# Forgetting decode of a two-layer hybrid step: four key and four value buffers in place of two and two, five groups loaded during attention

## What was changed

The forgetting decode gets four key and four value buffers, one for each group of a sequence. Three of the new places lie in the turned input `xT`, which no phase reads between the projection and the output part, and one among the weights in `W[0]`; two of the four 512-column places of the fifth blocks move from `W[0]` to the rest of `xT`. Key groups 0, 1 and 2 and value groups 0 and 2 of the first sequence are issued ahead of the decode. A load into a buffer waits for the same group of the sequence before. The last two groups of values, in place of three, go into key buffers. The stick-breaking decode keeps its buffers and its waits. The next weights, `out0`, now wait for the last use of the value buffer in `W[0]` too. The diff, cut to its core (left out are the semaphores' declarations and the lines that only put the kind of decode into `kT_d`):

```diff
@@ -221,7 +221,11 @@
-LAST_VALUES = {(SEQS - 2, 3): (0, 0), (SEQS - 1, 0): (1, 0), (SEQS - 1, 3): (0, 1)}
+LAST_VALUES = {"sb": {(SEQS - 2, 3): (0, 0), (SEQS - 1, 0): (1, 0), (SEQS - 1, 3): (0, 1)},
+               "fox": {(SEQS - 1, 3): (0, 0), (SEQS - 1, 2): (1, 0)}}
+
+
+EARLY_KEYS, EARLY_VALUES = (0, 1, 2), (0, 2)
...
@@ -361,11 +365,18 @@
         spare = W[1][:].rearrange("p k n -> p (k n)")
-        ringK = [spare[:, 0:PG8 * DA], branch[:, 0:PG8 * DA]]
-        kT_d = [branch[:, PG8 * DA + n * 512:PG8 * DA + (n + 1) * 512] for n in range(5)] + \
-            [spare[:, PG8 * DA + n * 512:PG8 * DA + (n + 1) * 512] for n in range(SLOTS - 5)] + \
-            [W[0][:, g, :] for g in range(GROUPS)]
-        ringV = cut(branch, 2 * PG8 * DA, 2, PG8 * DA)
+        xT_flat = xT[:].rearrange("p k n -> p (k n)")
+        in_xT = [xT_flat[:, i * PG8 * DA:(i + 1) * PG8 * DA] for i in range(3)]
+        xT_rest = [xT_flat[:, 3 * PG8 * DA + i * 512:3 * PG8 * DA + (i + 1) * 512] for i in range(2)]
+        in_W0 = W[0][:, 2:KC, :].rearrange("p k n -> p (k n)")[:, 0:PG8 * DA]
+        in_branch = [branch[:, i * PG8 * DA:(i + 1) * PG8 * DA] for i in (0, 2, 3)]
+        ringK = {"sb": [spare[:, 0:PG8 * DA], in_branch[0]],
+                 "fox": [spare[:, 0:PG8 * DA], in_xT[0], in_xT[1], in_branch[0]]}
+        ringV = {"sb": in_branch[1:], "fox": [in_xT[2], in_branch[1], in_W0, in_branch[2]]}
+        kT_eight = [branch[:, PG8 * DA + n * 512:PG8 * DA + (n + 1) * 512] for n in range(5)] + \
+            [spare[:, PG8 * DA + n * 512:PG8 * DA + (n + 1) * 512] for n in range(SLOTS - 5)]
+        kT_d = {"sb": kT_eight + [W[0][:, g, :] for g in range(GROUPS)],
+                "fox": kT_eight + xT_rest + [W[0][:, g, :] for g in range(2)]}
         at = 4 * PG8 * DA
...
@@ -582,36 +593,46 @@
                 s = dec[kind]
-                if not (isinstance(b, int) and 4 * b + g < 2):
-
-                    sp.wait_ge(s["kt_ready"], b * 20 + 5 * (g - 1))
+                ring = ringK[kind]
+                n = g % len(ring)
+                if kind == "sb" and not (is_first(b) and g < 2):
+
+                    sp.wait_ge(s["kt_ready"], b * BLOCKS + 5 * (g - 1))
+                if kind == "fox" and not is_first(b):
+
+                    sp.wait_ge(s["kt_ready"], b * BLOCKS + 5 * (g + 1) - BLOCKS)
                 for p, pg in enumerate(page_numbers(mybir.EngineType.SP, b * PAGES + g * PG8, pages_of_group)):
-                    sp.dma_start(page_place(ringK[g % 2], p), page_of(cache, L, pg))\
-                        .then_inc(s[f"k{g % 2}"], 16)
+                    sp.dma_start(page_place(ring[n], p), page_of(cache, L, pg)).then_inc(s[f"k{n}"], 16)
...
                 sp.wait_ge(proj_ready, TILES * (8 if kind == "sb" else 12))
-                load_k(L, kind, 0, 0)
+                early = (0,) if kind == "sb" else EARLY_KEYS
+                for g in early:
+                    load_k(L, kind, 0, g)
                 sp.wait_ge(phase_sem, 4 * ((ATT_S if kind == "sb" else ATT_F) + 1))
-                for g in range(1, GROUPS):
+                for g in range(len(early), GROUPS):
                     load_k(L, kind, 0, g, PG8 - BY_ACT)
...
-                for b, g in LAST_VALUES:
-                    place, use = LAST_VALUES[b, g]
+                for b, g in LAST_VALUES[kind]:
+                    place, use = LAST_VALUES[kind][b, g]
                     if use == 0:
-                        sp.wait_ge(s["kt_ready"], (SEQS - 1) * BLOCKS + 15 + 5 * place)
+                        turned_blocks = 15 + 5 * place if kind == "sb" else 5 * (place + 1)
+                        sp.wait_ge(s["kt_ready"], (SEQS - 1) * BLOCKS + turned_blocks)
                     else:
...
                     for p, pg in enumerate(page_numbers(mybir.EngineType.SP, b * PAGES + g * PG8, PG8)):
-                        sp.dma_start(page_place(ringK[place], p), page_of(CACHE[kind][1], L, pg))\
-                            .then_inc(s[f"v_last{place}"], 16)
+                        sp.dma_start(page_place(ringK[kind][place], p), page_of(CACHE[kind][1], L, pg))\
+                            .then_inc(s[f"k{place}"], 16)
                 sp.wait_ge(s["scores_done"], SEQS * SCORES)
+                if kind == "fox":
+
+                    sp.wait_ge(s["v_used"], (SEQS - 2) * GROUPS + 3)
                 load_weights(L, "fq" if kind == "sb" else "out0")
...
@@ -757,15 +778,30 @@
+                def issue_values(kind, b, g):
+                    ring = ringV[kind]
+                    n = g % len(ring)
+                    for p, pg in enumerate(page_numbers(mybir.EngineType.Pool, b * PAGES + g * PG8, PG8)):
+                        pool.dma_start(page_place(ring[n], p), page_of(CACHE[kind][1], L, pg))\
+                            .then_inc(v_in[kind][n], 16)
+
                 def load_values(kind):
-                    cache = CACHE[kind][1]
                     def load_group(b, g, used=None):
                         await_dma(dec[kind]["v_used"], b * GROUPS + g + 1 if used is None else used)
-                        for p, pg in enumerate(page_numbers(mybir.EngineType.Pool, b * PAGES + g * PG8, PG8)):
-                            pool.dma_start(page_place(ringV[:, g % 2], p), page_of(cache, L, pg))\
-                                .then_inc(v_in[kind][g % 2], 16)
+                        issue_values(kind, b, g)
+
+                    if kind == "fox":
+                        for g in range(GROUPS):
+                            if g not in EARLY_VALUES:
+                                issue_values(kind, 0, g)
+                        with pool.Fori(1, SEQS - 1) as b:
+                            for g in range(GROUPS):
+                                load_group(b, g, b * GROUPS + g + 1 - GROUPS)
+                        for g in range(2):
+                            load_group(SEQS - 1, g, (SEQS - 2) * GROUPS + g + 1)
+                        return
...
@@ -818,6 +854,8 @@
                     await_dma(logf_in[half], 16 * (L + 1))
+                for g in EARLY_VALUES:
+                    issue_values("fox", 0, g)
                 phase_over(pool, ATT_F)
...
@@ -1106,7 +1144,8 @@
                 s = dec[kind]
-                pe.sem_inc(s["v_used"], 2)
+                if kind == "sb":
+                    pe.sem_inc(s["v_used"], 2)
                 for c, at in enumerate((0, 2 * HD, 4 * HD, HD, 3 * HD)):
...
@@ -1142,8 +1181,11 @@
                         g, kk = n // 5, n % 5
+                        ring = ringK[kind]
+                        place = g % len(ring)
                         if kk == 0:
-                            pe.wait_ge(s[f"k{g % 2}"], PG8 * 16 * (b * 2 + g // 2 + 1))
+                            times = b * 2 + g // 2 + 1 if kind == "sb" else b + 1
+                            pe.wait_ge(s[f"k{place}"], PG8 * 16 * times)
                         if not is_first(b) or n >= 2:
...
@@ -1236,13 +1278,18 @@
                         pe.wait_ge(s["o_emptied"], b + 1)
-                    if isinstance(b, int) and (b, g) in LAST_VALUES:
-
-                        place, use = LAST_VALUES[b, g]
-                        values = ringK[place]
-                        pe.wait_ge(s[f"v_last{place}"], PG8 * 16 * (use + 1))
+                    if isinstance(b, int) and (b, g) in LAST_VALUES[kind]:
+
+                        place, use = LAST_VALUES[kind][b, g]
+                        values = ringK[kind][place]
+                        key_groups = SEQS * GROUPS // len(ringK[kind])
+                        pe.wait_ge(s[f"k{place}"], PG8 * 16 * (key_groups + use + 1))
+                    elif kind == "fox":
+                        values = ringV[kind][g]
+                        per_layer = SEQS - 1 if (SEQS - 1, g) in LAST_VALUES[kind] else SEQS
+                        pe.wait_ge(v_in[kind][g], PG8 * 16 * (b + 1 + L * per_layer))
                     else:
-                        values = ringV[:, g % 2]
+                        values = ringV[kind][g % 2]
                         per_layer = SEQS * 2 - 1 - g % 2
...
@@ -1582,13 +1629,15 @@
-                    if g >= 2:
+                    if kind == "sb" and g >= 2:
...
                     numbers = page_numbers(mybir.EngineType.Activation, g * PG8 + PG8 - BY_ACT, BY_ACT)
+                    ring = ringK[kind]
+                    n = g % len(ring)
                     for p, pg in enumerate(numbers, PG8 - BY_ACT):
-                        nc.scalar.dma_start(page_place(ringK[g % 2], p), page_of(CACHE[kind][0], L, pg))\
-                            .then_inc(s[f"k{g % 2}"], 16)
+                        nc.scalar.dma_start(page_place(ring[n], p), page_of(CACHE[kind][0], L, pg))\
+                            .then_inc(s[f"k{n}"], 16)
...
@@ -1626,12 +1675,12 @@
                     take_blocks(b, (4,))
-                    if is_first(b):
+                    if is_first(b) and kind == "sb":
                         bring_keys(2)
...
                     take_blocks(b, (8, 9))
```

(20 more changed lines are left out.)

## What the kernel has to compute

```python
def forgetting_attention(q, k, v, q_pos, k_pos, c_q, c_k):
    scale = HEAD_DIM ** -0.5
    ck = jnp.transpose(c_k, (0, 2, 1))[:, :, None, :]
    def one(args):
        qb, pb, cb = args
        s = (jnp.einsum('bthd,bshd->bhts', qb, k) * scale).astype(F32)
        s = s + jnp.transpose(cb, (0, 2, 1))[..., None] - ck
        mask = k_pos[None, :] <= pb[:, None]
        p = jax.nn.softmax(jnp.where(mask, s, -jnp.inf), axis=-1)
        return jnp.einsum('bhts,bshd->bthd', p.astype(v.dtype), v)
...
# in the mixer, for the 8 sequences of new rows (5 heads of 64, PAST_LEN 4096, pages of 128 rows):
kf_all = jnp.concatenate([fox_pk.astype(kf_new.dtype), kf_new], axis=1)
vf_all = jnp.concatenate([fox_pv.astype(vf_new.dtype), vf_new], axis=1)
...
def gather_pages(pool, page_table):
    g = pool[page_table]
    return g.reshape(g.shape[0], g.shape[1] * g.shape[2], *g.shape[3:])
```

## Baseline

| | before |
|---|---|
| time, median of 3 runs | 3559.62 us (3559.24 to 3565.13) |
| profiled execution | 3577.76 us, span 3576.2 us |
| TensorE busy | 3127.4 us (87%) |
| VectorE, ScalarE, GpSimd busy | 38%, 26%, 19% |
| moved by DMA | 439.84 MB, mean 123 GB/s |
| moved from 1060 to 1175 us (forgetting attention of the first layer) | mean 5 GB/s |
| decode of the forgetting branch | about 1172 to 1503 us and 2957 to 3303 us |

### Profiler output for the unedited kernel

How to read it: one execution, slowest core, us unless ns; L and a number is a source line. 1 busy time by engine, 2 the same in 40 slices (tenths; PEclk the granted TensorE clock), 3 DMA queues, 4 the chain that set the end, 5 groups by cost and what they waited for, 6 DMA issues and landing times. The chain is left out here.

```text
span 3576.2 us, 67659 instructions
## 1 busy us (share of the span) xinstructions
PE 3127.4 (87%) x25160; PEld 1967.8 (55%) x25160; DVE 1349.4 (38%) x2894; ACT 942.4 (26%) x1740; POOL 676.4 (19%) x1218
## 2 busy tenths in 40 slices
PE   6999999888899777799989999988879987778998
PEld 4556655555666455444455566555547654554443
DVE  3225155454424544211241350645453245432221
ACT  2012233433224333111020121434332243331110
POOL 0000033244110154200000000433441102441000
PEclk9999999888899799899989999999989998988999
DMA  5011101788310498710131011027881107885102
GB/s 171 28 35 36 41 20 34 243 292 289 117 52 1 145 314 289 252 58 11 47 98 32 25 35 54 5 75 266 286 305 53 43 2 240 299 286 180 56 30 73
DMA packets 164260, 439.84 MB, mean 123 GB/s; under 512 B 48865, under 2 KB 77186, under 8 KB 163938
## 3 DMA queue, kind: packets, MB, share of 16 engines
q1 hardware_dynamic: 107554, 245.34, 20.4%
q0 software_dynamic: 54208, 184.01, 14.8%
q10 hardware_dynamic: 2304, 7.87, 0.6%
HBM read 410.41 MB, written 26.65 MB: 122 GB/s over the span
## 5 line engine op out<-in xcount | busy, mean ns | idle before, releaser
L892 PE MATMUL ps<-W,xT 128*128 128x320 f32 (+7 forms) x5120 | 1492.6, 466 | 12.2 <-DVEq L496 11.5
L892 PEld LDWEIGHTS ps<-W,xT 128*128 128x128 f32 (+1 forms) x5120 | 857.6, 184 | 582.9 <-issue 292.7
L767 POOL DMA_DIRECT2D branch<-in_cache_fox_v_dram x464 | 238.5, 514 | 598.4 <-issue 553.4
L1154 PE MATMUL ps<-C,W 128*128 128x128 f32 x1280 | 230.1, 335 | 130.8 <-DMA W<-in_cache_fox_k_dram 56.3
L767 POOL DMA_DIRECT2D branch<-in_cache_sb_v_dram x464 | 245.2, 528 | 352.2 <-issue 310.8
L1154 PEld LDWEIGHTS ps<-C,W 128*128 128x128 f32 x1280 | 176.3, 171 | 219.6 <-issue 135.4
L1033 PE MATMUL ps<-branch 64*128 64x512 f32 (+7 forms) x480 | 211.6, 569 | 43.3 <-POOLq L496 19.9
L1154 PE MATMUL ps<-C,branch 128*128 128x128 f32 x1280 | 192.3, 291 | 56.5 <-DVE branch L2132 19.7
L1255 PE MATMUL ps<-branch 128*8 128x64 f32 x9600 | 179.6, 236 | 64.5 <-DMA branch<-in_cache_sb_v_dram 28.6
L1154 PEld LDWEIGHTS ps<-C,branch 128*128 128x128 f32 x1280 | 145.0, 147 | 139.8 <-issue 72.1
L1255 PEld LDWEIGHTS ps<-branch 128*8 128x8 f32 x9600 | 156.6, 100 | 88.5 <-DMA branch<-in_cache_sb_v_dram 32.0
(11 more groups left out here) (251 smaller groups left out, 3417.7 us busy)
## 6 DMA issues: line engine op xcount, KB each, us to landing
branch<-in_cache_sb_v_dram POOLq DMA_DIRECT2D x464, 160.0 KB, 5.1
branch<-in_cache_fox_v_dram POOLq DMA_DIRECT2D x464, 160.0 KB
W<-in_cache_sb_k_dram SPq DMA_DIRECT2D x248, 160.0 KB
W<-in_cache_fox_k_dram SPq DMA_DIRECT2D x248, 160.0 KB, 3.8
branch<-in_cache_sb_k_dram SPq DMA_DIRECT2D x240, 160.0 KB, 4.9
branch<-in_cache_fox_k_dram SPq DMA_DIRECT2D x240, 160.0 KB, 4.6
W<-in_w_in_dram SPq DMA_DIRECT2D x14, 1280.0 KB, 6.3
W<-in_w_in_dram SPq DMA_DIRECT2D x9, 1536.0 KB, 7.2
```

Of the source, the lines that this page charges most:

```text
L767: pool.dma_start(page_place(ringV[:, g % 2], p), page_of(cache, L, pg))\
L892: ins = pe.matmul(out, src[:, k, t * P:t * P + R], W[W_OF[seg]][:, k, a:z], start=(k == 0), stop=(k == kc - 1), **place)
L1154: ins = pe.transpose(ps[:, n % 2, m * P:(m + 1) * P], ringK[g % 2][:, at:at + P], ident)
```

## Measured

Change in run time: -3.3%.

| | before | after |
|---|---|---|
| time, median | 3559.43 us (3557.83 to 3565.13) | 3443.69 us (3433.41 to 3446.15) |
| ratio to before, 95% interval | | 0.9667 (0.9644 to 0.9689) |
| profiled execution | 3577.76 us, span 3576.2 us | 3443.23 us, span 3441.7 us |

A forecast was written before the change was run, and what follows sets the result against it. The prediction took TensorE's order of work, with its waits for loads, to end the forgetting decodes, neither TensorE nor DMA being full. From 3559.6 us it took 68 (65 of waits, a few for the clock): 3492 us, range 3455 to 3535.

The forecast's parts named there:

- Where the change acts and what it removes: In the two forgetting decodes: TensorE's waits for loads that two buffers hold back, 86.7 us, 69.2 us of them for keys.
- How much of the waits comes back: In the two forgetting decodes: about three quarters of TensorE's 86.7 us of load waits is taken back, 65 us.
- some waits for keys would stay: In the decodes' steady state: TensorE would ask for 318 GB/s, against an estimated 350 GB/s when full; no separate size.
- waits for evacuating copies would grow: In the forgetting decodes: TensorE's waits for copies of ACT and DVE grow in place of load waits; no separate size.
- The clock: TensorE's granted clock in the forgetting decodes, 0.91 and 0.89 mid-decode, falls less often and gives "a few more" us.
- The five early groups: At the forgetting decode's start: five groups of 1.31 MB lie ready, where one did; no separate size.
- The way to the other side: In the forgetting decodes: early value loads slow keys; 69.2 us key waits grow by half, 17.5 us vanish; 3577 us; slower 0.05.

## Afterwards

### Why the kernel gained more than was forecast

**The main cause.** The forgetting decode is faster because a load into a buffer may be issued a whole sequence ahead. With the eight buffers and the five early groups kept, but each load held back until the group two before it had been used, the kernel took 3559.08 us beside 3564.49 us of the kernel before, a ratio of 0.9974 where that of the change is 0.9667. TensorE's idle time in the two decodes was 157.3 us, as against 152.0 us before and 76.9 us after the change.

**Where the change acts and what it removes** was forecast rightly: 86.7 us of TensorE's waits for key and value loads, 69.2 us of them for keys. All of those are gone after the change. The Trainium skill (Perfetto Trace Analysis, Optimization Strategy) says that a gap which repeats on the engine that should be saturated can mean that there is too little SBUF or PSUM for the next tile, the number of buffers among the reasons. The trace agrees: the 86.7 us of repeated waits vanished when the loads could run ahead in four buffers for two, with 439.84 MB moved before and after.

**How much of the waits comes back** was put at 65 us, three quarters, since TensorE would ask for 318 GB/s and some waits for keys would stay. The size was 10 us short: idle time fell by 75.1 us. One of its reasons was wrong, as not one wait for keys stayed: the transfers ran at 350 GB/s over 187 us of each decode at a share of 0.93, so about 376 GB/s when full, where the forecast had reckoned with 350 when full. The other, that waits for evacuating copies would grow, held for VectorE alone, 22.4 to 34.9 us in both layers; ScalarE's, 11.9 us for its copies of keys into `branch` before, were 10.7 us after. Waits for a row maximum of VectorE grew too, from 0.3 to 5.6 us. In all, other waits grew by about 21 us, close to the quarter that was taken off; but 9.5 us of idle time before the value products, for which the profile shows no wait, went as well, and the forecast had not counted them. Their cause stays open.

**The clock** is the step that failed. That it would fall less often was forecast rightly, but the term was given "a few more" us, 3 of the 68, with no working, and measured 35.8 us; with 35.8 in its place the same sum would have given 3459 us. TensorE's busy time in the two decodes fell from 466.9 to 431.1 us for the same 3942 products in each, as the granted clock rose from 0.89 and 0.87 to 0.94. Two runs tie that to standing still. With empty loops in TensorE's own program, 32 pauses of about 10 us and no other change, the clock of the decodes fell to 0.77 and 0.76 and the busy time rose by 50.8 us. And when loads held back as above, with every operand in its new place, brought back waits like those of before, 31.7 of the 35.8 us came back with them. The other 4.1 us are not assigned.

The Trainium skill (TensorE: Matmul & The Clock Gate, Part 1, "What's actually happening") says of the clock: "the default state is throttled, and activity releases the throttle". The trace agrees: around one pause the granted clock is 1.00, then 0.50, which are its levels of 2.4 and 1.2 GHz, and it stays at 0.50 through the first products after the pause.

A bound for the size could have been read from the profile of before. A mean clock of 0.91 and 0.89 between levels of 1.0 and 0.5 means 18% and 22% of the 235 us in the middle of each decode at half clock, 42 and 52 us. If all of that is work which takes half as long at full clock, at most 21 and 26 us come back, 47 us in both layers. For the same products TensorE's busy time fell from 181.7 to 168.7 us in the first middle and from 180.4 to 162.9 us in the second, 30.5 us together; the other 5 us of the 35.8 lie at the ends of the decodes. The bound wasn't reached because a part of the time at half clock stayed or was idle: added up over stretches of half a microsecond, TensorE was busy at half clock for about 38 and 43 us of the middles before, and for 10 and 5 us after. Half of these 66 us less is 33 us.

**The sum.** 75.1 us of idle time and 35.8 us of busy time are 110.9 us, of 115.7 us measured by the medians. The remaining 5 us are not assigned; the stick-breaking decodes, which the change leaves alone, vary by more than that from trace to trace.

**The five early groups** were counted with the gain. They carry little of it: with one group of keys loaded early, as before the change, the kernel took 3457.22 us and no wait for a DMA came back. Its ratio to the kernel before is 0.969, that of the change 0.9667, with intervals that overlap. In its trace the decodes were 16 us longer in sum, at least partly because that edit had ScalarE issue eight more loads (6.90 us) ahead of its first copy.

**The way to the other side**, that values running ahead would take bandwidth from keys needed now, did not occur: no wait for keys is left after the change. With the values alone issued late the kernel took 3473.27 us, 0.9762 of the kernel before where the change takes 0.9667, with 34.4 us of waits for values and none for keys: holding the values back only cost time.

### What to carry to other kernels

Where a transfer's share is about 0.8 and the engine still waits for it in a regular beat, look at what allows the load to be issued, not at the bytes: here the same bytes in four buffers in place of two left no wait for them, and the same buffers without the earlier issue left 0.3% of the time. When waits of TensorE are about to go, price the clock too: with levels of 1.0 and 0.5, one less the mean granted clock, doubled, is the share of the stretch at half clock, and at most half of that time comes back beside the waits themselves (here 30.5 us of 47 in the middles of the decodes). Space for deeper rings can lie in tensors that are dead in this phase only, here the turned input and part of a weight buffer.

### What the runs showed of the hardware that was not expected

With loads always ready to run, the DMA engines moved more than the 350 GB/s that the rows of before had suggested as full. In the run with one early group, the first 37.6 us of the first forgetting decode, in 40 slices, were:

```profile
GB/s 0 54 234 349 305 289 240 343 376 403 403 436 403 420 414 420 434 398 414 414 430 403 425 425 409 425 403 426 392 414 420 409 420 409 420 381 341 240 27 16
```

Twenty-four of the 40 slices are above 400 GB/s and none passes 436. The Trainium skill (DMA: Bandwidth & Descriptors, Where 436 GB/s comes from) puts the ceiling of the 16 ports at 435.2 GB/s; the trace agrees, as its highest slice is 436 GB/s. In the run with pauses an empty loop of 30 turns on TensorE took about 10 us.
